# Strassen gate stage: x sums on VectorE, another order of the first products, and the output weights asked for later

**Trace summary.** One profiled execution on the slowest core, in us unless ns is written; L12 is line 12 of the kernel. 1 busy time (PEld: TensorE's weight loads), 2 busy tenths in 40 slices (PEclk: granted clock), 3 DMA queues, 4 the chain that ended last, 5 costly groups with the idle time before them and its releaser, 6 DMA issues.

```text
span 1959.8 us, 34418 instructions; the slowest of 8 cores (1925.3 to 1959.8 us)
## 1 busy us (share of the span) xinstructions
PE 1827.3 (93%) x11498; PEld 942.5 (48%) x11498; DVE 1041.5 (53%) x1680; ACT 612.1 (31%) x928; POOL 595.1 (30%) x1209
## 2 busy tenths in 40 slices
PE   5899989999999979999996699999999999699997
PEld 1444445556666555555553344454454454244443
DVE  1454545555566535566668554444444443339877
ACT  0343432223554445455555222222222222100000
POOL 3565545653544423223324131221121221100000
PEclk9999999999999989999998899999999999899999
DMA  9998869997897999775714665555554656897722
GB/s 153 152 159 145 139 124 146 171 183 179 148 175 148 176 166 176 151 198 153 181 36 172 148 149 144 150 156 146 140 161 130 172 136 138 189 282 264 256 80 86
DMA packets 83722, 311.56 MB, mean 159 GB/s; under 512 B 22496, under 2 KB 36320, under 8 KB 74464
## 3 DMA queue, kind: packets, MB, share of 16 engines
q0 software_dynamic: 34848, 123.92, 40.2%
q10 hardware_dynamic: 3584, 89.27, 15.5%
q1 hardware_dynamic: 45120, 96.18, 15.1%
HBM read 388.80 MB, written 133.69 MB: 267 GB/s over the span
## 4 chain that ended last, share of the span: by engine, by line
PE 75%; DMA 15%; ACT 3%; issue 3%; DVE 3%; POOL 1%; ACTq 0%; SPq 0%; DVEq 0%; POOLq 0%
PE p_acc L651 24%; PE p_g L791 17%; PE p_o L867 10%; PE p_g L814 8%; PE p_acc L673 6%; DMA cbk<-ck_b 3%; DMA xT<-xt 2%; DMA rawb<-wch 2%; DMA yw<-wch 2%; DMA hs<-xo 2%; DMA w<-w_za 2%; PE p_g L832 1%; PE p_st L714 1%; PE p_tr L700 1%; DMA biasQ<-bias_b 1%
## 5 line engine op out<-in xcount | busy, mean ns | idle before, releaser
L651 PE MATMUL p_acc<-w,xT 128*128 128x512 bf16 (+1 forms) x2800 | 632.7, 373 | 31.5 <-DMA w<-w_b2kv 16.8
L651 PEld LDWEIGHTS p_acc<-w,xT 128*128 128x128 bf16 x2800 | 260.9, 98 | 300.9 <-issue 70.2
L867 PE MATMUL p_o<-wo,mT 128*128 128x512 bf16 x1088 | 236.8, 381 | 2.9 <-DVE hs L1327 2.9
L956 ACT ACTIVATE PT<-p_st 128x1024 bf16<-128x1024 f32 x165 | 168.1, 1019 | 184.9 <-PE p_st L714 110.1
L673 PE MATMUL p_acc<-xT,w 128*128 128x256 bf16 x1536 | 186.5, 277 | 0.0
L1089 DVE TENSOR_TENSOR PT<-PT,maskt 128x1024 bf16<-128x1024 bf16 x165 | 119.1, 722 | 119.8 <-ACT PT L956 118.3
L791 PE MATMUL p_g<-xx,ct 128*128 128x512 bf16 x768 | 177.5, 381 | 5.2 <-DVE xx L1247 4.6
L1496 POOL TENSOR_TENSOR mo<-ga_t,gb_t 128x512 bf16<-128x512 f32 x64 | 83.0, 1299 | 296.8 <-DVE gb_t L1301 295.5
L867 PEld LDWEIGHTS p_o<-wo,mT 128*128 128x128 bf16 x1088 | 106.8, 98 | 132.8 <-issue 5.7
L673 PEld LDWEIGHTS p_acc<-xT,w 128*128 128x128 bf16 x1536 | 147.5, 99 | 28.9 <-issue 10.0
L791 PE MATMUL p_g<-xa,cd 128*128 128x512 bf16 x512 | 121.2, 391 | 9.2 <-DVE cd L1238 9.2
(11 more groups left out here) (159 smaller groups left out, 2522.1 us busy)
## 6 DMA issues: line engine op xcount, KB each, us to landing
sst_b<-cache_b ACTq DMA_DIRECT2D x64, 1020.0 KB, 7.5
xT<-xt POOLq DMA_DIRECT2D x73, 512.0 KB, 11.4
hs<-xo SPq DMA_DIRECT2D x17, 1024.0 KB, 10.1
cbk<-ck_b POOLq DMA_DIRECT2D x16, 1024.0 KB, 11.4
y<-hs SPq DMA_DIRECT2D x16, 1024.0 KB, 6.7
sst_b<-cache_b ACTq DMA_DIRECT2D x16, 1008.0 KB, 7.7
xs<-xT SPq DMA_DIRECT2D x17, 512.0 KB, 9.1
xT<-xs SPq DMA_DIRECT2D x17, 512.0 KB, 9.1
```

The costliest lines, as they stand in the source:

```text
L651: mm = e.matmul(p_acc[st["bank"]][:, 0:st["w"]], lhsT=xT[n % 4][:, k, :], rhs=wslot[st["slot"]][:, k, 0:st["w"]], start=(k == 0), stop=(k ...
L867: mm = e.matmul(po[b][:], lhsT=mT[n % 2][:, k, tl * 128:(tl + 1) * 128], rhs=wo[cg][:, k, :], start=(k == 0), stop=(k == 15))
L956: e.activation(out=PT[st["u"] % 2][:], in_=p_st[:], func=AF.Exp, scale=SCALE).then_inc(exped, 1)
```

**Old kernel.**

| what | value |
|---|---|
| median of 3 runs | 1960.31 us (1959.96 to 2022.93) |
| profiled execution | 1961.53 us; span of its slowest core (core 3) 1959.8 us |
| other cores | spans 1925.3 to 1959.8 us; mean granted clock 0.973 to 0.980 |
| TensorE (PE) busy | 1827.3 us, 93% |
| VectorE (DVE), ScalarE (ACT), GpSimd (POOL) busy | 1041.5, 612.1 and 595.1 us |
| queue q0 (GpSimd's casting loads) | 123.92 MB in 40.2% of the 16 DMA engines' span |
| queue q1 | 96.18 MB in 15.1% |
| PE in 1460 to 1620 us | 160 of 160 us busy |
| PE in 1660 to 1700 us | 22.5 of 40 us busy, DMA engines 101% |
| start of the output products | 1708.4 us |

**Computes.**

```python
h = x @ w_in + b_in              # q, k, v, SiLU gates of two attention mixers; merge gates g_a, g_b (2048 wide each)
ya = attention_a * silu(z_a)     # 1024 wide
yb = attention_b * silu(z_b)     # 512 wide
m = sigmoid(g_a) * (ya @ w_br_a) + sigmoid(g_b) * (yb @ w_br_b)
x = layer_norm(alpha * x + m @ w_out) * ln_g + ln_b
```

**Change tried.**

- X2 and X6 of both token groups are made by VectorE (`dve_x`), no longer by GpSimd (`pool_x`).
- In item 0, T7 and T6 are made earlier, among attention's last steps; the products' order is M1, MB1, MB2, MA1, MA2, M7, M6, and it has no sample product: chunk 0's sample product now belongs to the last item.
- `rawA` and `rawB` of chunk 1 are both asked for when the five weight sums of chunk 0 are there; T1 and D3 of chunk 1 are made between item 0's sums.
- The first two `wo` blocks are asked for behind the last `yw`, in the last item of chunk 15, not at the start of that chunk's first item; the first m tile is loaded back after that item's stores too.
- The background copies of ScalarE's queue are spread a little differently.

```diff
-    put(end_p - 2, 2.6, op="GX5", t=tiles[-1])
-    put(end_p - 3, 6, op="GX2", t=tiles[-1])
-    put(end_p + 2, 2.6, op="GX1", t=tiles[-1])
+    put(end_p - 2, 2.6, op="GX", nm="X5", t=tiles[-1])
+    put(end_p + 1, 2.6, op="GX", nm="X2", t=tiles[-1])
+    put(end_p + 2, 2.6, op="GW2", t=tiles[-1])
+    put(end_p + 4, 2.6, op="GX", nm="X1", t=tiles[-1])
...
-                items.append(dict(..., samp=p == 0, ...))
+                items.append(dict(..., samp=p == 0 and l > 0 or l == 16, ...))
...
-        HEAD = ["M3", "M4", "M5", "M2", "M1", "MB1", "MB2", "M7", "M6", "S", "MA1", "MA2"]
+        HEAD = ["M3", "M4", "M5", "M2", "M1", "MB1", "MB2", "MA1", "MA2", "M7", "M6"]
...
-                for _ in range(0 if not 1 <= it["l"] < 16 else 2 if it["p"] == 0 else 1 + (it["l"] % 3 == 0)):
+                for _ in range(0 if not 2 <= it["l"] < 16 else 2 if it["p"] == 0 else 1 + (it["l"] % 3 > 0)):
...
+                elif op == "GW2":
+                    for nm in ("T7", "T6"):
+                        dve_weights(e, 0, nm)
...
         def dve_output(e):
-            dve_weights(e, 0, "T7")
-            dve_weights(e, 0, "T6")
             dve_x(e, 0, "X7")
+            dve_x(e, 0, "X6")
...
-            e.wait_ge(packed, len(tiles))
-            ...
-            e.wait_ge(y_done, n_y)
-            load_raw(e, 1, True, False)
+            e.wait_ge(cp_done, C_A)
+            e.wait_ge(cmb_rdy, 5)
+            load_raw(e, 1)
             pool_output(e)
...
                 if it["samp"]:
-                    e.wait_ge(g_full, it["full"]["S"])
-                    e.wait_ge(cmb_rdy, 5 * (l + 1))
-                    load_raw(e, l + 1, l > 0, True)
+                    if l < 16:
+                        e.wait_ge(g_full, it["full"]["S"])
+                        e.wait_ge(cmb_rdy, 5 * (l + 1))
+                        load_raw(e, l + 1)
...
-                if it is last_p0:
-                    load_wo(e, 0)
-                    load_wo(e, 1)
...
                 if it["last"] and l < 16:
                     e.wait_ge(g_full, it["full"][it["order"][-1]])
                     load_yw(e, l + 1)
-                if q == 0:
-                    pool_x(e, 1, "X6")
+                    if l == 15:
+                        load_wo(e, 0)
+                        load_wo(e, 1)
...
-                if it is last_p0:
-                    m_stored(it["mo"]["T2"] + 1)
+                if it["l"] == 15 and it["last"]:
+                    m_stored(last_p0["mo"]["T2"] + 1)
                     load_m(0)
                     load_h(0)
```

More of the change, by code:

```diff
@@ L493, in build_program @@
         rawA_in, rawB_in, yw_in = sems("rawA_in", 2), sem("rawB_in"), sem("yw_in")
-        cmb_rdy, xd_rdy, xq_rdy = sem("cmb_rdy"), sem("xd_rdy"), sem("xq_rdy")
+        cmb_rdy, xd_rdy = sem("cmb_rdy"), sem("xd_rdy")
         g_full, copied, g_sum, sig_rdy, gated, m_rdy = (sem(n) for n in ("g_full", "copied", "g_sum", "sig_rdy", "gated", "m_rdy"))
@@ L586, in build_program @@
             for p in pairs:
-                items.append(dict(q=len(items), l=l, c=c, p=p, samp=p == 0, fresh=p == pairs[0], last=p == pairs[-1]))
+                items.append(dict(q=len(items), l=l, c=c, p=p, samp=p == 0 and l > 0 or l == 16, fresh=p == pairs[0], last=p == pairs[-1]))
         STD = ["M5", "M2", "M1", "M3", "M4", "M7", "M6", "S", "MA1", "MB1", "MA2", "MB2"]
         STD_BANK = dict(M5=0, M2=1, M1=2, M3=3, M4=4, S=3, MA1=5, MB1=6, MA2=7, MB2=2)
-        HEAD = ["M3", "M4", "M5", "M2", "M1", "MB1", "MB2", "M7", "M6", "S", "MA1", "MA2"]
-        HEAD_BANK = dict(M3=0, M4=1, M5=2, M2=3, M1=4, MB1=6, MB2=7, S=5, MA1=4, MA2=6)
+        HEAD = ["M3", "M4", "M5", "M2", "M1", "MB1", "MB2", "MA1", "MA2", "M7", "M6"]
+        HEAD_BANK = dict(M3=0, M4=1, M5=2, M2=3, M1=4, MB1=6, MB2=7, MA1=5, MA2=4)
         n_full = n_copied = n_sum = n_sig = n_gated = n_m = n_mo = 0
@@ L604, in build_program @@
             n_sig += 6 if it["samp"] else 4
-            g_order = ["MB1", "MB2", "S", "MA1", "MA2"] if it["q"] == 0 else ["S", "MA1", "MB1", "MA2", "MB2"]
+            g_order = ["MB1", "MB2", "MA1", "MA2"] if it["q"] == 0 else ["S", "MA1", "MB1", "MA2", "MB2"]
             it["g_order"] = [x for x in g_order if x in order]
@@ L625, in build_program @@
         s_items = [it for it in items if it["samp"]]
-        x_rdy = {(0, "X5"): (xd_rdy, 1), (0, "X1"): (xd_rdy, 2), (0, "X7"): (xd_rdy, 3), (0, "X2"): (xq_rdy, 1), (0, "X6"): (xq_rdy, 2),
-                 (1, "X5"): (xd_rdy, 4), (1, "X2"): (xd_rdy, 5), (1, "X1"): (xd_rdy, 6), (1, "X7"): (xd_rdy, 7), (1, "X6"): (xq_rdy, 3)}
+        for i, it in enumerate(s_items):
+            it["s_no"] = i
+        x_rdy = {(p, nm): (xd_rdy, 5 * p + i) for p in range(2) for i, nm in enumerate(("X5", "X2", "X1", "X7", "X6"), 1)}
         RAW = (("A11", 0, 0), ("A22", 4, 1), ("X7", 0, 1), ("X6", 4, 0))
@@ L801, in pe_branch @@
                 e.wait_ge(*it["free"][nm])
-            elif q == 0:
+            elif nm[1] == "B":
                 e.wait_ge(fin_dve, units[-1]["fd"])
@@ L819, in pe_sample @@
             l, b = it["l"], it["bank"]["S"]
[L820 to L823, removed]
+            e.wait_ge(*it["free"]["S"])
+            if it["s_no"] == 0:
                 e.wait_ge(xs_in, 16)
-                e.wait_ge(y_done, n_y)
                 e.wait_ge(ya1_in[1], 16)
@@ L863, in pe_output @@
                     e.wait_ge(g_sum, n_sum)
+                elif b == 2:
+                    e.wait_ge(gated, last_it["gated"]["S"])
                 elif b >= 4:
@@ L1004, in act_output @@
                     e.wait_ge(g_full, it["full"]["S"])
-                    if it["l"]:
-                        e.wait_ge(gated, s_items[it["l"] - 1]["gated"]["S"])
+                    if it["s_no"]:
+                        e.wait_ge(gated, s_items[it["s_no"] - 1]["gated"]["S"])
                     for j, col in enumerate((12, 28)):
@@ L1113, in dve_attention @@
                         dve_weights(e, 0, nm)
[L1114 to L1117, removed]
+                elif op == "GW2":
+                    for nm in ("T7", "T6"):
+                        dve_weights(e, 0, nm)
+                elif op == "GX":
+                    if st["nm"] == "X2":
+                        z_ = t["z"][1]
+                        e.wait_ge(acc_full[z_["bank"]], z_["use"] + 1)
+                    dve_x(e, 0, st["nm"])
                 elif op == "FIN":
@@ L1243, in dve_x @@
             a, b, how = {"X5": ("A11", "X7", ALU.add), "X2": ("X6", "A22", ALU.add), "X1": ("A11", "A22", ALU.add),
-                         "X7": ("A22", "X7", ALU.subtract)}[nm]
+                         "X7": ("A22", "X7", ALU.subtract), "X6": ("A11", "X6", ALU.subtract)}[nm]
             for s_ in (a, b):
@@ L1272, in dve_gates @@
             if q == 0:
+                dve_weights(e, 1, "T1")
                 dve_product(e, it, "MB1", gB[0], "C12")
@@ L1283, in dve_gates @@
             if q == 0:
+                dve_weights(e, 1, "D3")
                 dve_product(e, it, "MB2", gB[1], "C22")
@@ L1286, in dve_gates @@
                 e.wait_ge(sig_rdy, it["sig"]["SB"])
-                if l:
-                    e.wait_ge(m_rdy, s_items[l - 1]["m"]["S"])
+                if it["s_no"]:
+                    e.wait_ge(m_rdy, s_items[it["s_no"] - 1]["m"]["S"])
                 e.tensor_tensor(out=tS[:], in0=b["S"][:, 256:512], in1=sS[:], op=ALU.mult).then_inc(gated, 1)
@@ L1309, in dve_output @@
                 if it["q"] == 0:
-                    for nm in ("T1", "D3", "D4", "T7", "T6"):
+                    for nm in ("D4", "T7", "T6"):
                         dve_weights(e, 1, nm)
@@ L1319, in dve_output @@
                     dve_x(e, 1, "X7")
+                    dve_x(e, 1, "X6")
             for x in out_order():
@@ L1391, in pool_attention @@
                     e.wait_ge(y_done, b0_sfin["y"])
-                    load_raw(e, 0, True, True)
+                    load_raw(e, 0)
                     load_yw(e, 0)
[L1394 to L1398, removed]
                 elif op == "CL":
@@ L1448, in rope, with load_raw @@
             e.tensor_tensor(out=X[:, :, 1, :], in0=c_[:, :, 1, :], in1=s_[:, :, 0, :], op=ALU.add).then_inc(roped, 1)
-        def load_raw(e, l, a, b):
+        def load_raw(e, l):
             src = wch_d[chunks[l]].rearrange("p (k n) -> p k n", k=44)
[L1453 to L1456, removed]
+            e.dma_start(out=rawA[l % 2][:].rearrange("p a k n -> p (a k) n"), in_=src[:, 0:16]).then_inc(rawA_in[l % 2], 16)
+            e.dma_start(out=rawB[:].rearrange("p a k n -> p (a k) n"), in_=src[:, 16:32]).then_inc(rawB_in, 16)
         def load_yw(e, l):
             e.dma_start(out=yw[:], in_=wch_d[chunks[l]].rearrange("p (k n) -> p k n", k=44)[:, 32:44]).then_inc(yw_in, 16)
[L1462 to L1470, removed]
         def load_wo(e, k):
@@ L1479, in pool_output @@
                 if it["samp"]:
-                    e.wait_ge(g_full, it["full"]["S"])
```

(13 more changed lines are left out.)

**Predicted.** The prediction took the kernel as bound by TensorE, so only its standstills on entering and leaving the gate stage counted. It summed 1960 - 27 (entry) - 7 (exit) = 1926 us, range 1912 to 1941.

**Outcome.** Change in run time: -1.3%.

The changed kernel takes 1935.12 us (median of 4 runs, 1934.33 to 1935.64), the kernel before 1960.84 us (median of 4: 1959.96, 1960.31, 1961.36 and 2022.93). The ratio is 0.987, 95% interval 0.9851 to 0.9889: 25.7 us, 1.3% faster. The span of the changed kernel's slowest core is 1932.6 us (1959.8 before).

The account below looks back on a forecast made before the run.

Parts of the forecast that it names:

- 27 us gained at the entry to the gate stage: Entering the gate stage: TensorE's waits for the mask and a weight difference go, less new VectorE and load waits; minus 27 us.
- 7 us at the exit: Leaving the gate stage: yw comes ahead of wo, but wo is then late; minus 7 us, not minus 17.
- The x sums: Entry: with the sums on VectorE, 2.28 us each, TensorE's 11.4 us mask wait goes; about 5 us enter VectorE's queue.
- The 9.2 us wait for a weight difference: Entry: it goes because both halves of chunk 1 are asked for after chunk 0's five weight sums, not behind the sample product.
- The 16.9 us wait for yw: Exit: TensorE stands 16.9 us because the last yw waits behind two wo blocks asked for 27 us before it.
- the late wo blocks: Exit: wo, m tiles and residual rows must move from 1676 us on; later wo blocks lose a few microseconds.
- The output products: Exit: they were expected to start at about 1699 us instead of 1708.
- the term for the reordering: Exit: asking for yw ahead of the two wo blocks was to gain 7 us.
- the sample product's move: Entry: chunk 0's sample product, 2.6 us, only moves to the end.
- The waits for the X7 sum (4.6 us) and the sample rows (2.3 us): Entry: both waits are hidden behind the branch products and counted within the about 31 us before subtracting 4 us.

**Why the prediction was right in its sum and wrong in its parts.**

The forecast was 1926 us (1912 to 1941), from 27 us gained at the entry to the gate stage and 7 us at the exit. Measured: 1935.1 us, 25.7 us faster. In the medians of the four longer cores of one execution each, the entry is 27.0 us shorter (80.8 to 53.8 us) and the exit 1.7 us longer (288.8 to 290.5).

The main cause, of the edits that were run alone, is one line that the forecast left out, the one that spreads the background copies of the caches. With this line alone changed in the kernel before, the entry is 12.1 us shorter and the exit 11.4 us, 23.5 of the 25.3 us that the whole change gains in the two. All other edits together bring 14.9 us more at the entry (68.7 to 53.8 us) and lose 13.1 us at the exit (277.4 to 290.5).

| part of the change | entry | exit | how measured |
|---|---|---|---|
| new spread of the cache copies | -12.1 | -11.4 | this line alone in the kernel before |
| X2 and X6 of the first token group on VectorE | -9.3 | | put back alone, the entry took 63.1 us |
| wo, first m tile and first residual rows asked for behind yw | | +14.8 | put back alone, the exit took 275.7 us |
| other edits | -5.6 | -1.7 | the remainder, if the parts add; not measured alone |

The remainder holds the sample product of chunk 0, 2.5 us that only moved from the entry to the exit. The changed kernel with the old spread of the copies was not run, so what the line is worth beside the other edits is not shown; at the entry the earlier request for rawB may have cured the same wait without it.

- **The x sums, right.** The forecast said that GpSimd's two sums of 8 to 9 us stretch small VectorE operations, that TensorE waits 11.4 us for the mask behind them, and that VectorE makes such a sum in 2.3 us. With the two sums put back on GpSimd, two VectorE operations of 0.7 us took 6.5 and 8.1 us again, PE waited 11.7 us and the entry grew by 9.3 us. The Trainium skill, in "SBUF — State Buffer", section "Who interferes with whom", says that the pair of ports which VectorE and GpSimd share is an exclusive lock, and that a VectorE instruction with two inputs in SBUF contends with a GpSimd instruction that reads SBUF. The trace agrees: VectorE's 8.07 us operation, begun at 1052.49 us, ends at 1060.6, 0.6 us behind GpSimd's second sum.
- **The 9.2 us wait for a weight difference, gone as forecast, but wrong in its cause.** The forecast let it go because both halves of chunk 1 are asked for earlier. But in the kernel before, two cache copies of 1 MB each are asked for at 1098.6 and 1099.2 us, on both sides of the request for rawB at 1099.1, and rawB takes 16.3 us. With only the copies spread anew, rawB was still asked for at 1099.7 us, landed in 5.4 us, and the wait was gone. The early request works too: with rawB of chunk 1 asked for late in the changed kernel, TensorE waited 4.2 to 5.1 us for the difference and the entry was 5.6 us longer, with no large copy beside the load.
- **The 16.9 us wait for yw, wrong in its cause.** The forecast put it down to the two wo blocks ahead of yw in the queue. With the wo blocks ahead of yw in the changed kernel it was 0.9 us on the slowest core, and with the copies spread anew in the kernel before 1.2 us. Two copies of 2.06 MB together were asked for just before the blocks. In the 15 us from the request for wo they had 47.6% of the DMA engines' time and the casting queue 42.0%, with 0.86 MB moved; with only the copies spread anew the casting queue had 98.8% and moved 2.56 MB. The forecast took the copies for a small edit and gave them no term in its sum, and this is the step that failed.
- **The exit, mis-sized: 7 us gained was forecast, 1.7 us were lost** (0.8 us gained without the sample product). That the late wo blocks would give gain back was forecast. The output products were to start 9 us earlier; counted from the last item's start they start 6.4 us earlier (31.2 against 37.6 us, medians of the longer cores), with 2.5 us of sample product now ahead of them. On core 5 this is 29.0 against 36.9 us, but then a wait of 11.2 us for residual rows follows, against 3.5 us before. So the term for the reordering had the wrong sign: asking for wo, the first m tile and the first residual rows late costs 14.8 us by itself, against the copies' gain of 11.4.
- **Why the late requests cost so much.** By the casting queue's share in the kernel before (123.92 MB in 40.2% of 1960 us), a block takes about 13 us of all DMA engines, an estimate, and there are four. With the first two asked for in chunk 15's first item the engines were full from 1625 to 1640 us; in the changed kernel they are 30% busy from 1625 to 1645 us on core 5, and full from 1645 to about 1740 us. With three quarters of blocks 2 and 3 left out, the wait for residual rows vanished and the exit took 278.7 us. With the residual rows put ahead of blocks 2 and 3 the exit took 296.5 us: a wait of 16.9 us for wo took the rows' place.
- **The range held by luck at the exit.** Without the 11.4 us that the copies brought there, and if the parts add, the kernel would have taken about 1946.5 us, an estimate, outside 1912 to 1941. The entry's 27.0 us equal the forecast's 27, but the forecast counted the sample product's move as no gain, so 24.5 us answer to it, and one part was credited to the wrong edit. The waits for the X7 sum (4.6 us) and the sample rows (2.3 us) are gone as forecast.

**What to carry to other kernels.**

A wait on one transfer in the profile names the transfer that came last, not what delayed it: before a cure is chosen, read every queue's share of the DMA engines in that stretch and what the other engines asked for just ahead of it. Background copies belong where no transfer on the critical path is in flight. A large load should not be moved behind an urgent small one if the stretch that it leaves has idle DMA engines and the one that it enters has none.

**What the runs showed of the hardware.**

Two queues that both had work got equal numbers of packets here, not equal time. The DMA queues on core 5 of the changed kernel, from 1672 to 1690 us (packets, MB, share of 16 engines):

```profile
q0 software_dynamic: 181, 2.70, 89.2%
q1 hardware_dynamic: 179, 0.68, 12.4%
```

and from 1690 to 1705 us:

```profile
q0 software_dynamic: 162, 2.39, 96.7%
q1 hardware_dynamic: 164, 0.12, 3.2%
```

The casting loads' packets carry 15 KB each (2.70 MB by 181), those of q1 3.8 KB and then 0.7 KB. So in a turn each, the small packets of q1 get little of the time. SyncE's wait for two stores of m of 128 KB each:

```profile
SPq L1632 <- DMA m_s<-mo: 45.5, 1, 45.5
```

The residual rows, asked for behind these stores, are kept out as well. Two such stores asked for from 1642 us on, before the wo blocks, landed in 2.1 us. Once the wo blocks are through, from 1715 to 1740 us, q1 moves 382 GB/s. The Trainium skill, in "DMA: Bandwidth & Descriptors", section "Queues, rings and completion order", says that a DMA engine takes turns between its queues packet by packet; the trace agrees, with 181 to 179 and 162 to 164 packets.

The granted clock fell near its lower level (1.2 of 2.4 GHz, 0.50) in the exit's waits of both kernels and was still there when TensorE went on. On core 5 before, TensorE stood for 16.8 us until 1695.5 us, and the clock was 0.52 from 1690 to 1700 us and 1.00 from 1700 to 1710. After, it stood for 11.2 us until 1715.3 us, and the clock was 0.55 from 1710 to 1720 us and 1.00 from 1720 to 1730.
